# Expert weights in runs of 4 KB, the flip ahead of the copy of places, every second block's places turned by 8, in a one-layer hybrid decoder step

## The chip, the cores and the metric

One core of a Trainium2 chip runs the whole program. The metric is the device time of one execution in microseconds, the median of several. The engines are TensorE (PE; PEld is its weight load), VectorE (DVE), ScalarE (ACT), GpSimd (POOL) and SyncE (SP), which issues most transfers; 16 DMA engines carry them.

## What is computed

One layer for 1,024 prompt tokens, 16 meta tokens and 64 sample tokens, model width 1,024, all in float32: a mixer (gated DeltaNet heads beside Mamba-2 heads), a layer norm, a mixture of 32 experts, a second layer norm. The experts are what the change touches:

```python
g_val, g_idx = lax.top_k(softmax(hf @ router_g), 1)          # one of 4 groups
e_val, e_idx = lax.top_k(softmax(e_logits of that group), 2)  # 2 of its 8 experts
gate = g_val * e_val / sum(e_val)
...
def block(args):
    tok, e = args
    xb = h[tok]
    return (jax.nn.silu(xb @ w1[e]) * (xb @ w3[e])) @ w2[e]
y = zeros.at[slot_tok].add(out * slot_w[:, None])
x = layer_norm(ALPHA * x + y)
```

w1 and w3 are 1024 x 512 for each expert, w2 is 512 x 1024. The layer's output is needed for 1,088 tokens (the meta tokens' is not), so 2,176 pairs of token and expert are worked on.

## The kernel before

The program runs in stages, with a barrier of all engines between two: projections with their convolution (to about 440 us), the mixer's chunks, norms and router products (to about 850 us), the routing (852 to 885 us), the experts (to about 1455 us) and the last layer norm.

**Routing.** DVE finds each token's two experts and its place: a block is 96 tokens (BLK) of one expert, in three units of 32 (CG). Tokens fill a block from place 0 on. A product gives `listed`, one column per block with the token at each of its 96 places and its gate. Twelve small products with the identity (L2338) then copy `listed` to bank 3 so that place r*32+t of a block stands in unit r on partitions t, 32+t, 64+t and 96+t; DVE makes from it `slot` (L2461, the row number in DRAM: 4 times the token plus the partition's quarter) and `sgate` (L2462). An empty place gets a row number out of bounds and isn't transferred. The first three experts' weights are loaded meanwhile.

**Experts.** 32 experts give 33 blocks here, since one expert has more than 96 tokens. For each block n:

- POOL gathers three units of token rows into `xg` by indirect DMA (L2551), a quarter row of 256 numbers (1 KB) for each partition.
- DVE turns them over 32 by 32 (x_flip, L2676), takes the next block's row numbers (L2670), forms the gated product (gate, L2682, L2684) when ACT has made the tanh (L2637), copies output row numbers and gates of block n-1 (mark, L2689, L2690), and turns the hidden values over into `hT` (h_flip, L2696).
- TensorE runs 192 up products (L2583) in four quarters, then the 96 down products of block n-1 (L2599).
- ACT evicts the down products times the gate into `eo` (L2644), and POOL scatters `eo` by three indirect DMAs that add onto DRAM rows (L2558).

mark(n-1) and the eviction wait for the rows scattered from block n-2 to have landed (semaphore e_st), since both overwrite what these read. The down products of block n wait for the eviction of block n-1 and for h_flip(n). Each engine runs its own fixed order; semaphores join them.

**Weights.** Three sets of buffers. An expert has six loads of 1 MB: w13 in quarters q = 0 to 3 (`[P, 2, 4, 256]`, 8 KB in a partition), w2 in halves (`[P, 2, 1024]`, 8 KB). SP issues a quarter for expert n+3 when TensorE has finished that quarter of block n (e_up, L2498), and a half of w2 after the down products of its half (e_out, L2501). 198 such loads are made. In DRAM a partition's 8 KB lie together: one run of 8 KB for each partition.

**The last block.** Its down product is made with 512 columns and 96 rows (L2621) after the last h_flip, and kept in `eo_last`, which the last stage adds by token number (`listed`), not by scatter.

## Time and profile before

| | |
|---|---|
| median of 3 runs | 1500.67 us (1500.10 to 1501.69) |
| profiled execution, device time | 1500.76 us |
| its span, first to last instruction | 1498.8 us |
| mean granted TensorE clock | 0.972 of 2.4 GHz |
| busy: PE, PEld, DVE, ACT, POOL | 1391.8, 978.2, 669.8, 309.7, 570.4 us |
| DMA | 130,611 packets, 324.39 MB |

The stages can be told by the slices of the page, each 37.5 us: the expert stage is the long stretch with DMA at nine tenths. Times in the rows below count from the span's start. In a timeline row the bracket gives the time that the engine stood idle before the instruction and what released it; "issue" there is a wait for nothing that the profile shows.

### The profile page before, as it was taken

How to read it: one execution, taken by the hardware profiler on the slowest of the kernel's cores; microseconds unless marked ns; L12 is line 12 of the kernel's file. 1: busy time of each engine (PE TensorE's matmuls, PEld its weight loads, DVE VectorE, ACT ScalarE, POOL GpSimd, SP SyncE). 2: the span in 40 equal slices, each digit the busy share in tenths (PEclk: the TensorE clock that was granted, in tenths of full speed). 3: DMA queues.
4: the chain of work that ended last, by engine and by line, in shares of the span. 5: the costliest groups of instructions: out<-in, count | busy, mean ns of one | idle time of the engine just before them, and what ended most of it. 6: DMA issues, size and time to landing. Idle time of an engine off the chain costs nothing. (4 is left out here: it accounts for less than half of the span.)

```text
span 1498.8 us, 33453 instructions
## 1 busy us (share of the span) xinstructions
PE 1391.8 (93%) x13775; PEld 978.2 (65%) x13775; DVE 669.8 (45%) x1337; ACT 309.7 (21%) x843; POOL 570.4 (38%) x453
## 2 busy tenths in 40 slices
PE   8999999989998999999999579999999989999864
PEld 4688888866676677888777345666666656666531
DVE  3756888833325557766666441211211211111117
ACT  1311010122103444444442100101001000100015
POOL 4212424312223325554333113444544544445435
PEclk9999999999998999999999879999999999999987
DMA  6343233353136132221321499999999999999935
GB/s 245 88 110 96 62 89 89 75 172 95 64 95 246 71 99 110 79 87 65 113 92 43 161 419 362 392 396 399 400 395 402 399 392 394 396 395 392 372 92 213
DMA packets 130611, 324.39 MB, mean 216 GB/s; under 512 B 48528, under 2 KB 86876, under 8 KB 103912
## 3 DMA queue, kind: packets, MB, share of 16 engines
q1 hardware_dynamic: 110440, 300.59, 53.3%
q0 software_dynamic: 18944, 18.27, 5.6%
q10 hardware_dynamic: 1152, 4.52, 0.8%
q8 instruction: 48, 0.79, 0.2%
q14 instruction: 27, 0.22, 0.1%
HBM read 284.08 MB, written 47.74 MB: 221 GB/s over the span
## 5 line engine op out<-in xcount | busy, mean ns | idle before, releaser
L2583 PE MATMUL bank<-sb_arena 128*32 128x256 f32 x6336 | 354.6, 383 | 11.7 <-DVE sb_arena L2684 5.7
L2583 PEld LDWEIGHTS bank<-sb_arena 128*32 128x32 f32 x6336 | 229.6, 111 | 130.9 <-issue 15.6
L507 PE MATMUL bank<-sb_arena 128*128 128x276 f32 x1008 | 235.0, 396 | 0.0
L2558 POOL DMA_INDIRECT d_acc<-sb_arena,sb_oidx x96 | 152.0, 1583 | 198.1 <-ACT sb_arena L2644 169.5
L507 PEld LDWEIGHTS bank<-sb_arena 128*128 128x128 f32 x1008 | 191.4, 190 | 43.6
L2599 PE MATMUL bank<-sb_arena 128*32 128x256 f32 x3072 | 173.1, 380 | 11.9 <-ACT sb_arena L2644 11.3
L2599 PEld LDWEIGHTS bank<-sb_arena 128*32 128x32 f32 x3072 | 110.2, 110 | 71.4 <-ACT sb_arena L2644 14.4
L2551 POOL DMA_INDIRECT sb_arena<-d_x,sb_idx x105 | 108.8, 1036 | 114.4 <-DVE sb_idx L2670 50.9
L2689 DVE TENSOR_SCALAR sb_oidx<-sb_slot 128x3 int32 x32 | 5.6, 174 | 299.1 <-DMA d_acc<-sb_arena,sb_oidx 298.7
L2644 ACT ACTIVATE sb_arena<-bank,sb_arena 128x256 f32<-128x256 f32 x96 | 38.5, 472 | 415.6 <-DVE sb_arena L2690 410.9
L1267 PE MATMUL bank<-sb_arena 128*128 128x512 f32 (+1 forms) x256 | 119.8, 597 | 0.0
L2676 DVE STREAM_TRANSPOSE sb_arena<-sb_arena 128x768 f32<-128x768 f32 x34 | 33.3, 979 | 141.8 <-PE bank L2583 72.6
L585 DVE SCALAR_TENSOR_TENSOR sb_arena<-sb_arena 128x1040 f32<-128x1040 f32 x60 | 94.5, 1575 | 2.1
L1036 PE MATMUL bank<-sb_arena 128*128 128x384 f32 (+1 forms) x256 | 85.4, 486 | 6.0 <-DVE sb_arena L1814 6.0
L2126 POOL TENSOR_TENSOR sb_arena<-sb_arena,sb_mask 128x512 f32<-128x512 f32 x48 | 65.7, 1374 | 32.5 <-PE bank L1148 20.2
L1036 PEld LDWEIGHTS bank<-sb_arena 128*128 128x128 f32 x256 | 48.0, 194 | 37.1 <-DVE sb_arena L1814 6.9
L2103 POOL TENSOR_TENSOR sb_arena<-sb_arena,sb_phalf 128x4 f32<-128x4 f32 (+1 forms) x9 | 9.1, 1010 | 162.5 <-DVE sb_arena L1742 162.5
L458 PE MATMUL bank<-sb_arena 128*128 128x368 f32 x192 | 62.9, 489 | 6.7 <-DMA sb_arena<-xT 6.7
L1267 PEld LDWEIGHTS bank<-sb_arena 128*128 128x128 f32 (+1 forms) x256 | 42.8, 184 | 37.3 <-issue 36.7
L380 ACT ACTIVATE sb_arena<-sb_arena 128x1104 f32<-128x1104 f32 x20 | 22.5, 1125 | 206.2 <-DVE sb_arena L586 206.1
L1553 ACT ACTIVATE sb_arena<-bank 128x256 f32<-128x256 f32 (+1 forms) x102 | 38.6, 379 | 124.1 <-PE bank L1148 121.5
L1884 DVE TENSOR_TENSOR sb_arena<-sb_arena,bank 128x256 f32<-128x256 f32 (+1 forms) x102 | 41.3, 413 | 46.5 <-PE bank L1170 31.0
(385 smaller groups left out, 1835.6 us busy)
## 6 DMA issues: line engine op xcount, KB each, us to landing
sb_arena<-w SPq DMA_DIRECT2D x198, 1024.0 KB, 28.9
sb_arena<-w_conv SPq DMA_DIRECT2D x28, 512.0 KB, 4.8
sb_arena<-d_conv SPq DMA_DIRECT2D x7, 1792.0 KB, 7.3
d_conv<-sb_arena SPq DMA_DIRECT2D x22, 512.0 KB, 3.3
sb_arena<-d_gam SPq DMA_DIRECT2D x8, 768.0 KB, 5.5
d_x<-sb_arena SPq DMA_DIRECT2D x9, 512.0 KB, 2.6
sb_arena<-xT ACTq DMA_DIRECT2D x8, 552.0 KB, 9.7
sb_arena<-w_out SPq DMA_DIRECT2D x8, 512.0 KB, 7.7
```

What stands on the lines that cost most here:

```text
L458: last = e.matmul(bank[3 * r + s][:, 0:TN], wring[n % NV][:, k, :], xT[:, k, TN * s:TN * s + TN], start=(k == 0), stop=(k == KT - 1))
L507: last = e.matmul(bank[at + t][:, 0:HT // 2], weights[:, k, :], x[:, k, HT // 2 * t:HT // 2 * t + HT // 2], start=(k == 0), stop=(k == HK ...
L585: e.scalar_tensor_tensor(aP, raw[r][:, i:i + TP], convw[:, n, i:i + 1], aP, ALU.mult, ALU.add)
L1036: mm = e.matmul((D0, D1)[j % 2][:, 0:c1 - c0], gw[m % NSLOT][:, k, :], xT[:, k, c0:c1], start=(k == 0), stop=(k == KT - 1))
L1267: last = e.matmul((D0, D1)[half][0:m, :], mixT[:, k, 0:m], wo[:, k, half * 512:(half + 1) * 512], start=(k == 0), stop=(k == KT - 1))
L1553: e.activation(ys[0:n, h0:h0 + 2, 0:n], heads(bY)[0:n, 0:2, 0:n], ACT.Copy).then_inc(S[f"lv_ys{s}"], 1)
L1884: e.tensor_tensor(d, d, heads(bZ)[0:n, 0:2, 0:n], ALU.subtract).then_inc(S[f"lv_x{s}"], 1)
L2126: e.tensor_tensor(bt[level % 2][0:n, :, 0:n], at[0:n, :, 0:n], bc1(mk(i)[0:n, LV + level, 0:n], n, GH, n), ALU.mult).then_inc(S["lv_bt"], 1)
L2551: e.indirect_dma_start(xg[:, r, :], None, rows_in, bass.IndirectOffsetOnAxis(ap=idx[:, r:r + 1], axis=0), bounds_check=LAST_ROW, oob_is_er ...
L2558: e.indirect_dma_start(rows_out, bass.IndirectOffsetOnAxis(ap=oidx[:, r:r + 1], axis=0), eo[:, r, :], None, bounds_check=LAST_ROW, oob_is_ ...
L2583: mm = e.matmul(bank[UPB + r][j * CG:(j + 1) * CG, 0:2 * P], xgT[:, 2 * q + k, r * CG:(r + 1) * CG], w13[s][q][:, k, j, :], start=(q == 0 ...
L2599: mm = e.matmul(bank[OUT + r][j * CG:(j + 1) * CG, 0:256], hT[:, c, r * CG:(r + 1) * CG], w2[s][h][:, k, j * 256:(j + 1) * 256], start=(c ...
```

## The change

Four edits.

1. The weights' arrays in DRAM are rearranged: each MB is now two pieces of 128 partitions x 4 KB, and a load reads, for each partition, 4 KB from the first and 4 KB from the second piece. Bytes and destination are the same.
2. `listed` columns with an odd number are turned: in each unit the token at place t goes to place t + 8, modulo 32 (TURN). POOL builds a turned identity with two copies; the 12 small products become 24 of half the columns, even ones with the identity and odd ones with the turned one. One more product and an ACT copy turn the odd columns of `listed` itself, for the last block's token numbers. Odd and even columns mostly alternate from block to block.
3. In DVE's loop h_flip(b) comes ahead of mark(b-1).
4. Two semaphores for it.

```diff
-        "w13": np.stack([f["w1"][0], f["w3"][0]], 2).reshape(E, 4, 4, 2, CG, 2, 4, P).transpose(0, 2, 1, 4, 3, 6, 5, 7).reshape(E, 4, P, KT * 2 * P),
-        "w2": f["w2"][0].reshape(E, 4, 2, 2, CG, D).transpose(0, 2, 1, 4, 3, 5).reshape(E, 2, P, -1),
+        "w13": np.stack([f["w1"][0], f["w3"][0]], 2).reshape(E, 4, 4, 2, CG, 2, 4, P).transpose(0, 2, 3, 1, 4, 6, 5, 7).reshape(E, 4, 2, P, KT * P),
+        "w2": f["w2"][0].reshape(E, 4, 2, 2, CG, D).transpose(0, 2, 3, 1, 4, 5).reshape(E, 2, 2, P, D),
...
-                    e.dma_start(w13[s][q].rearrange("p k j n -> p (k j n)"), src).then_inc(W["w13" + "abcd"[q] + str(s)], 16)
+                    e.dma_start(w13[s][q].rearrange("p k j n -> p k (j n)"), src).then_inc(W["w13" + "abcd"[q] + str(s)], 16)
...
-                        load13(q, ex % NSET, a["w13"][ex, q])
+                        load13(q, ex % NSET, a["w13"][ex, q].rearrange("k p m -> p k m"))
...
+TURN = 8
...
+                units = ident[0:BLK, 0:BLK].rearrange("p (r t) -> p r t", r=NR)
+                e.tensor_copy(turned[:, :, 0:TURN], units[:, :, CG - TURN:CG])
+                e.tensor_copy(turned[:, :, TURN:CG], units[:, :, 0:CG - TURN]).then_inc(S["r_turn"], 1)
...
                 for r in range(NR):
                     for j in range(P // CG):
-                        last = e.matmul(bank[3][j * CG:(j + 1) * CG, r * 2 * NBMAX:(r + 1) * 2 * NBMAX].rearrange("p (a n) -> p a n", a=2), ident[0:BLK, r * CG:(r + 1) * CG],
-                                        listed[0:BLK, :, 0:NBMAX], start=True, stop=True)
+                        places = bank[3][j * CG:(j + 1) * CG, r * 2 * NBMAX:(r + 1) * 2 * NBMAX].rearrange("p (a n) -> p a n", a=2)
+                        for odd in range(2):
+                            last = e.matmul(columns(places, odd), turned[:, r, :] if odd else ident[0:BLK, r * CG:(r + 1) * CG],
+                                            columns(listed[0:BLK, :, 0:NBMAX], odd), start=True, stop=True)
                 last.then_inc(S["r_pe"], 1)
+                e.matmul(bank[4][0:BLK, 0:NBMAX].rearrange("p (a n) -> p a n", a=2), turned.rearrange("p r t -> p (r t)"),
+                         columns(listed[0:BLK, :, 0:NBMAX], 1), start=True, stop=True).then_inc(S["r_order"], 1)
...
+                e.wait_ge(S["r_order"], 1)
+                odd = listed[0:BLK, :, 0:NBMAX].rearrange("p a (n two) -> p a n two", two=2)[:, :, :, 1:2].rearrange("p a n x -> p a (n x)")
+                e.activation(odd, bank[4][0:BLK, 0:NBMAX].rearrange("p (a n) -> p a n", a=2), ACT.Copy)
...
                     gate(b)
+                    h_flip(b)
                     mark(e.snap(b - 1))
-                    h_flip(b)
```

DVE, in the loop over blocks, from the gated product to the end of the turn; first before (L2682 and L2684 gate, L2689 and L2690 mark, L2696 h_flip):

```order
L2682 SCALAR_TENSOR_TENSOR sb_arena<-sb_arena,bank 128x384
L2684 TENSOR_TENSOR sb_arena<-sb_arena,bank 128x384
L2660 ISA
L2660 TENSOR_LOAD sb_order
L2660 ISA x2
L2688 ISA
L2689 ISA
L2689 TENSOR_SCALAR sb_oidx<-sb_slot 128x3
L2690 REGISTER_ALU
L2690 TENSOR_SCALAR sb_arena<-sb_sgate 128x3
L2695 REGISTER_ALU
L2696 STREAM_TRANSPOSE sb_arena<-sb_arena 128x384
```

and after, where the lines are 17 further down (L2713 is h_flip, L2706 and L2707 are mark):

```order
L2699 SCALAR_TENSOR_TENSOR sb_arena<-sb_arena,bank 128x384
L2701 TENSOR_TENSOR sb_arena<-sb_arena,bank 128x384
L2712 REGISTER_ALU
L2713 STREAM_TRANSPOSE sb_arena<-sb_arena 128x384
L2677 ISA
L2677 TENSOR_LOAD sb_order
L2677 ISA x2
L2705 ISA
L2706 ISA
L2706 TENSOR_SCALAR sb_oidx<-sb_slot 128x3
L2707 REGISTER_ALU
L2707 TENSOR_SCALAR sb_arena<-sb_sgate 128x3
```

The flip moved from the last place to that right behind the gated product, so it stands ahead of the register work and both copies of mark.

TensorE, at the end of the routing; first before (L2338 makes the copies of places in bank 3):

```order
L2333 MATMUL bank<-sb_arena 96x108 x18
L2338 MATMUL bank<-sb_listed,sb_ident 32x108 x12
L2303 UNCONDITIONAL_BRANCH
```

and after (L2350 with the identity for even columns and with the turned one, in the arena, for odd columns, L2353 for `listed` itself):

```order
L2338 MATMUL bank<-sb_arena 96x108 x18
L2350 MATMUL bank<-sb_listed,sb_ident 32x54
L2350 MATMUL bank<-sb_listed,sb_arena 32x54
L2350 MATMUL bank<-sb_listed,sb_ident 32x54
L2350 MATMUL bank<-sb_listed,sb_arena 32x54
...
L2350 MATMUL bank<-sb_listed,sb_arena 32x54
L2353 MATMUL bank<-sb_listed,sb_arena 96x54
L2305 UNCONDITIONAL_BRANCH
```

Twelve products of 108 columns became 24 of 54, and one of 54 columns and 96 rows came behind them.

SP, in the expert stage, where the weights' loads stand; first before:

```order
L2498 DMA sb_arena<-w 128x2048 x8
L2501 DMA sb_arena<-w 128x2048 x2
L2498 DMA sb_arena<-w 128x2048 x4
L2501 DMA sb_arena<-w 128x2048 x2
L2498 DMA sb_arena<-w 128x2048 x4
```

and after:

```order
L2515 DMA sb_arena<-w 128x2x1024 x8
L2518 DMA sb_arena<-w 128x2x1024 x2
L2515 DMA sb_arena<-w 128x2x1024 x4
L2518 DMA sb_arena<-w 128x2x1024 x2
L2515 DMA sb_arena<-w 128x2x1024 x4
```

Number and order of the loads are as before; each is now 128 x 2 pieces of 1,024 numbers.

## Rows read from the trace of the kernel before

**Rows 1.** page, 40 slices of 37.5 us: DMA busy tenths, then GB/s.

```profile
DMA  6343233353136132221321499999999999999935
GB/s 245 88 110 96 62 89 89 75 172 95 64 95 246 71 99 110 79 87 65 113 92 43 161 419 362 392 396 399 400 395 402 399 392 394 396 395 392 372 92 213
```

**Rows 2.** timeline, SP's issues of expert weights: start us, us, engine, line, what, count.

```profile
932.41 8.10 SPq L2498 DMA_DIRECT2D sb_arena<-w  x4
947.95 8.10 SPq L2498 DMA_DIRECT2D sb_arena<-w  x4
```

**Rows 3.** timeline, one block: start us, us, engine, line, what, [idle before <-releaser].

```profile
1111.79 0.17 DVE L2689 TENSOR_SCALAR sb_oidx<-sb_slot 128x3 int32 x1 [11.26 <-DMA d_acc<-sb_arena,sb_oidx]
1113.70 5.39 PE L2599 MATMUL bank<-sb_arena 128*32 128x256 f32 x96 [1.21 <-ACT sb_arena L2644]
1117.39 1.58 POOL L2558 DMA_INDIRECT d_acc<-sb_arena,sb_oidx  x1 [0.30 <-issue]
```

**Rows 4.** source view of L2498 in 930:1000, then twice of 1300:1400 (durations in ns).

```profile
DMA to landing us min/median/max: 8.2/12.8/16.3
...
L2498 SPq DMA_DIRECT2D sb_arena<-w x22: 333/2662/8355, 1299.6 to 1395.2; - x22
DMA to landing us min/median/max: 29.0/31.3/35.5
```

**Rows 5.** timeline, TensorE near the last experts.

```profile
1389.27 2.32 PEld L2583 LDWEIGHTS bank<-sb_arena 128*32 128x32 f32 x48 [0.37 <-DMA sb_arena<-w]
1395.38 5.56 PE L2599 MATMUL bank<-sb_arena 128*32 128x256 f32 x96 [0.55 <-DMA sb_arena<-w]
...
1400.80 2.33 PEld L2583 LDWEIGHTS bank<-sb_arena 128*32 128x32 f32 x44 [0.34 <-issue]
1407.07 9.87 PE L2583 MATMUL bank<-sb_arena 128*32 128x256 f32 x146 [3.45 <-issue]
```

**Rows 6.** DMA view of 856:872 (8 KB runs), then of 1462:1468 (4 KB runs).

```profile
DMA packets 940, 6.78 MB, mean 424 GB/s; under 512 B 112, under 2 KB 112, under 8 KB 112
...
DMA packets 679, 2.45 MB, mean 409 GB/s; under 512 B 80, under 2 KB 80, under 8 KB 679
```

**Rows 7.** windows: busy of PE, PEld, DVE, ACT, POOL; PEclk, DMA share, GB/s.

```profile
470.00:475.00 5.00, 3.34 (x27) 3.05 (x25) 4.97 (x9) 0.77 (x2) 5.00 (x5) 1.00 1.02 412
1415.00:1420.00 5.00, 5.00 (x97) 3.01 (x92) 2.19 (x4) 0.49 (x1) 2.70 (x3) 1.00 0.96 319
1420.00:1425.00 5.00, 5.00 (x100) 3.04 (x96) 0.00 (x0) 0.00 (x0) 2.08 (x3) 1.00 0.75 248
1425.00:1430.00 5.00, 5.00 (x100) 3.04 (x96) 0.82 (x3) 1.20 (x3) 1.69 (x2) 1.00 0.52 200
1430.00:1435.00 5.00, 5.00 (x100) 3.04 (x96) 2.03 (x4) 0.49 (x1) 3.52 (x4) 1.00 0.53 136
1435.00:1440.00 5.00, 3.05 (x53) 1.61 (x46) 0.99 (x4) 0.60 (x2) 2.09 (x2) 1.00 0.13 34
```

**Rows 8.** DMA view of 905:1400: packets, MB, share of 16 engines.

```profile
q1 hardware_dynamic: 24589, 179.12, 88.4%
q0 software_dynamic: 16481, 16.16, 14.7%
```

**Rows 9.** timeline, end of the routing stage.

```profile
883.26 0.76 PE L2338 MATMUL bank<-sb_listed,sb_ident 96*32 96x108 f32 x24 [0.72 <-DVE sb_listed L2458]
```

**Rows 10.** timeline, end of the expert stage and start of the last.

```profile
1432.32 5.55 PE L2599 MATMUL bank<-sb_arena 128*32 128x256 f32 x94
1438.94 0.17 DVE L2689 TENSOR_SCALAR sb_oidx<-sb_slot 128x3 int32 x1 [3.77 <-DMA d_acc<-sb_arena,sb_oidx]
1439.82 7.11 PE L2621 MATMUL bank<-sb_arena 128*96 128x512 f32 x16 [1.95 <-DVE sb_arena L2696]
1442.61 1.00 POOL L2551 DMA_INDIRECT sb_arena<-d_x,sb_idx  x1 [4.12 <-PE bank L2621]
...
1456.42 4.65 SPq L2746 DMA_DIRECT2D sb_arena<-d_acc  x9
```

More of the change, by code:

```diff
@@ L2273, in program @@
         bf = A(P, 2, NTT)
+        turned = A(BLK, NR, CG)
         rowi = sb("rowi", [P, E], I32)
@@ L2292, in program @@
         eo = R(P, NR, 256)
-        sem("r_in", "r_v", "r_sub", "r_exp", "r_pe", "r_pf", "r_ohb")
+        sem("r_in", "r_v", "r_sub", "r_exp", "r_pe", "r_pf", "r_ohb", "r_turn", "r_order")
         def t4(t):
@@ L2308, in _ @@
                     for q in range(4):
-                        e.dma_start(w13[s][q].rearrange("p k j n -> p (k j n)"), a["w13"][s, q]).then_inc(W["w13" + "abcd"[q] + str(s)], 16)
+                        e.dma_start(w13[s][q].rearrange("p k j n -> p k (j n)"), a["w13"][s, q].rearrange("k p m -> p k m")).then_inc(W["w13" + "abcd"[q] + str(s)], 16)
                     for h in range(2):
-                        e.dma_start(w2[s][h].rearrange("p k n -> p (k n)"), a["w2"][s, h]).then_inc(W["w2" + "ab"[h] + str(s)], 16)
+                        e.dma_start(w2[s][h], a["w2"][s, h].rearrange("k p m -> p k m")).then_inc(W["w2" + "ab"[h] + str(s)], 16)
                 e.wait_ge(S["r_in"], 16)
@@ L2334, in _, with columns @@
                 last.then_inc(S["r_pe"], 1)
+                e.wait_ge(S["r_turn"], 1)
                 e.wait_ge(S["r_sub"], 6)
+                def columns(ap, odd):
+                    return ap.rearrange("p a (n two) -> p a n two", two=2)[:, :, :, odd:odd + 1].rearrange("p a n x -> p a (n x)")
                 for r in range(NR):
                     for j in range(P // CG):
-                        last = e.matmul(bank[3][j * CG:(j + 1) * CG, r * 2 * NBMAX:(r + 1) * 2 * NBMAX].rearrange("p (a n) -> p a n", a=2), ident[0:BLK, r * CG:(r + 1) * CG],
-                                        listed[0:BLK, :, 0:NBMAX], start=True, stop=True)
+                        places = bank[3][j * CG:(j + 1) * CG, r * 2 * NBMAX:(r + 1) * 2 * NBMAX].rearrange("p (a n) -> p a n", a=2)
+                        for odd in range(2):
+                            last = e.matmul(columns(places, odd), turned[:, r, :] if odd else ident[0:BLK, r * CG:(r + 1) * CG],
+                                            columns(listed[0:BLK, :, 0:NBMAX], odd), start=True, stop=True)
                 last.then_inc(S["r_pe"], 1)
+                e.matmul(bank[4][0:BLK, 0:NBMAX].rearrange("p (a n) -> p a n", a=2), turned.rearrange("p r t -> p (r t)"),
+                         columns(listed[0:BLK, :, 0:NBMAX], 1), start=True, stop=True).then_inc(S["r_order"], 1)
             @block.gpsimd
             def _(e):
+                units = ident[0:BLK, 0:BLK].rearrange("p (r t) -> p r t", r=NR)
+                e.tensor_copy(turned[:, :, 0:TURN], units[:, :, CG - TURN:CG])
+                e.tensor_copy(turned[:, :, TURN:CG], units[:, :, 0:CG - TURN]).then_inc(S["r_turn"], 1)
                 e.memset(xg, 0.0)
@@ L2497, in load13 @@
                 def load13(q, s, src):
-                    e.dma_start(w13[s][q].rearrange("p k j n -> p (k j n)"), src).then_inc(W["w13" + "abcd"[q] + str(s)], 16)
+                    e.dma_start(w13[s][q].rearrange("p k j n -> p k (j n)"), src).then_inc(W["w13" + "abcd"[q] + str(s)], 16)
                 def load2(h, s, src):
-                    e.dma_start(w2[s][h].rearrange("p k n -> p (k n)"), src).then_inc(W["w2" + "ab"[h] + str(s)], 16)
+                    e.dma_start(w2[s][h], src).then_inc(W["w2" + "ab"[h] + str(s)], 16)
                 def first_down(ex):
@@ L2505, in first_down @@
                         e.wait_ge(S["e_out"], 2 * (ex - NSET) + h + 1)
-                        load2(h, ex % NSET, a["w2"][ex, h])
+                        load2(h, ex % NSET, a["w2"][ex, h].rearrange("k p m -> p k m"))
                 for ex in range(NSET, E):
@@ L2518, in later13 @@
                 def later13(q, ex):
-                    load13(q, UP_SET, a["w13"][bass.ds(ex, 1), q].rearrange("x p m -> p (x m)"))
+                    load13(q, UP_SET, a["w13"][bass.ds(ex, 1), q].rearrange("x k p m -> p (x k) m"))
                 def later2(h, s, ex):
-                    load2(h, s, a["w2"][bass.ds(ex, 1), h].rearrange("x p m -> p (x m)"))
+                    load2(h, s, a["w2"][bass.ds(ex, 1), h].rearrange("x k p m -> p (x k) m"))
                 with e.Fori(E, last + 1) as b:
```

## The prediction

> **What bounds the kernel now.** I read the page's slices first. From about 855 to 1420 us, the expert stage, the DMA engines stand at nine tenths in every slice and move 362 to 419 GB/s [rows 1]. TensorE is nearly as busy there, so the share of busy time names two candidates and decides nothing. Three further readings do.
>
> First, TensorE's own pace. SP issues an expert's next four weight loads as TensorE finishes the quarters of a block; early in the stage these groups lie 15.54 us apart [rows 2]. That is a block's pace when nothing is late. From the first quarter of block 2 (932.41) to that of block 31 (about 1403.5, a quarter of 2.7 us after the start at 1400.80 [rows 5]) it is 471.1 us for 29 blocks, 16.24 us each.
>
> Second, what costs that 0.7 us. In one block I see DVE's copy of the output places (L2689) wait 11.26 us for the rows scattered a block earlier; ACT's eviction comes behind it, POOL's three scatters behind that, and TensorE's down product waits 1.21 us [rows 3]. The last of the next scatters is issued at 1117.39 and must land before the next copy: a loop in which the landing of scattered rows takes most of a block's time.
>
> Third, how late the weights are. From issue to landing a load takes 12.8 us at 930 to 1000 and 31.3 us at 1300 to 1400, and by then an issue lasts up to 8355 ns, so SP stands before a full queue [rows 4]. Demand is above supply all the way: the lead of the buffers is being used up. It is gone at 1389, where TensorE waits 0.37, then 0.55 us for weights, and starts block 31 at 1400.80 after another short stop [rows 5]. So **the weights' delivery sets the end**; all that makes TensorE wait earlier only moves its arrival at that point. Behind it lies one stop of 3.45 us that is no weight's (the straight code after the loop), which gives deliveries some 2 us of slack at the very end.
>
> Which delivery? The share of the DMA engines falls 0.96, 0.75, 0.52, 0.53, 0.13 between 1415 and 1440 [rows 7] while the last loads are still awaited. The 16 engines end at different times: against 1.03, the mean of the stage (88.4% and 14.7% [rows 8]), up to about 1438 the missing share sums to 0.4 + 1.4 + 2.6 + 2.5 + 2.6 = 9.5 us. An average engine is done 9.5 us before the slowest, and a load lands with the slowest one. Its extra work can only be gathered and scattered rows (14.7% of DMA time), since weights are dealt out evenly.
>
> **Runs of 4 KB.** Same bytes, twice the packets. The trace has both sizes with nothing else in the queues: 424 GB/s with 8 KB, 409 with 4 KB [rows 6], and 412 in another stretch whose runs are 4 KB [rows 7]. A load of 1.0486 MB thus takes 2.473 us against 2.545 (at 412) or 2.564 (at 409): +0.072 or +0.091. 198 loads are made; the first 22 come before a backlog exists (their delay fits in idle moments of the queue), and about 12 land after TensorE takes block 31. For 164 loads that is +11.8 or +14.9 us at the end. I take 11.8, the longer-mixed stretch. From below: no row shows 4 KB weights interleaved with scatters, where per-packet cost might overlap; 0. From above: 14.9. A gain of rate is excluded: same bytes, at least the same fixed work per packet.
>
> What the shorter run does give: if a scattered row takes turns with one weight packet, it now waits behind half the bytes. Of the 11.26 us that DVE waits [rows 3] some 4 would go (estimate: the rows of three scatters, 24 on a full engine, each behind 4 KB less, which is half of the 0.31 us that 8 KB need at a sixteenth of 424 GB/s), the loop falls below 15.54 us and TensorE's 1.21 us waits vanish. This I cost at nothing, since what is late next is the weights: TensorE reaches the end of its lead around block 20 instead of 29 and waits there for the same deliveries.
>
> The Trainium skill (DMA: Bandwidth & Descriptors, Queues, rings and completion order) says that a DMA engine alternates between its queues a packet at a time; that speaks for this change, and the wait of 11.26 us fits it. By it alone, with the weights early enough, the pace would be 15.54 us, the third rival below.
>
> **Turning by 8.** If the slowest engine got only the average, 9.5 us would go; if another becomes as full, 0. Tokens fill a block from its first place, so of each unit of 32 the first places are the fullest. I assume that four neighbouring places go to a fixed pair of engines. With the experts' token counts that the reference's inputs give (36 to 98, 66 a block), the eight groups of four hold 289, 273, 264 ... 190 tokens in the first 29 blocks, mean 244. Turned by two groups in every second block, the fullest holds 283: groups 0 and 1 are relieved, and group 2 is fullest now. The excess falls from 45 to 39, 13%; 13% of 9.5 us is **-1.3 us**.
>
> The Trainium skill (same page, The descriptor swizzle) has engine 0 write partitions 0 to 3 and 32 to 35, which is this assumption; the trace's views don't name engines.
>
> **The extra routing.** POOL copies twice at its stage's start; the weights already load there at 856 [rows 6], and the products that need the copies start at 883.26 [rows 9]. TensorE makes 24 small products in place of 12, recorded as 24 in 0.76 us [rows 9]: +0.55 us before DVE may copy the slots. ACT's rewrite of the list runs beside DVE's two copies. Everything behind shifts, also the start of the backlog: **+0.6 us**.
>
> **The flip ahead of the copy.** In the loop h_flip no longer waits for scattered rows. Its reader is the down product of the next turn, a whole up product away, so nothing is gained; the copy now stands behind the flip's 0.6 us, but can't help before the down product of the block before has ended, which is what the flip waits for. 0 in the loop. After the last block it counts: the copy waits until 1438.94 for scattered rows, the flip follows and the last product starts at 1439.82; the product before it starts at 1432.32 and takes 5.55 us in the records, its last instruction leaving near 1437.5, so a flip at once starts it near 1438.2. POOL's last gather waits for that product (1442.61), then come three scatters, their landing and the next stage at 1456.42 [rows 10]: **-1.6 us**. If POOL were held by something else, 0.
>
> **Sum.** 11.8 + 0.6 - 1.3 - 1.6 = +9.5 us against the profiled execution (1500.76 us, span 1498.8; the median shown is 1500.67): **1510.3 us**, 0.6% slower.
>
> **Rivals.**
> A. The slowest engine is relieved fully and 4 KB costs nothing under load. For: the 9.5 us are real. Against: a neighbour group is nearly as full, and 424 against 409. Time: 1500.8 + 0.6 - 1.6 - 9.5 = 1490.3. Chance 0.13.
> B. 4 KB costs nothing next to scatters (or the runs are merged again into 8 KB packets, so that the change doesn't do what it says): 1500.8 + 0.6 - 1.3 - 1.6 = 1498.5; with a third of the price 1502. Chance 0.16.
> C. The weights are no bound; the loop of scattered rows is, and shorter runs take it away. It decides only if TensorE never waits for weights before block 31. Gain 29 x 0.70 = 20.3 us: 1500.8 - 20.3 - 1.0 = 1479.5. Against: the waits of 0.37 and 0.55 us, and landing times that rise all along. Chance 0.05.
> D. Worse: 4 KB costs 14.9 us and more beside scatters, and TensorE, now waiting in every block from 20 on, falls to half clock near the end: the 146 products from 1407.07 take 9.87 us where 96 take 5.39 elsewhere [rows 3, 5], 1.7 us more, and it could come twice. 1510.3 + 3.1 + 3.4 = 1516.8, up to 1520. Chance 0.08.
> Forecast, 1503 to 1516: 0.58 with its own spread.
>
> **How the numbers follow.** About 0.2% (3 us) is what a measurement of this kernel can tell from no change: below 1497.7 faster, above 1503.7 slower. Faster: A, C and a little of B, 0.19. Same: most of B, 0.15. Slower: 0.66. The range leaves out A, C and the top of D: 1496 to 1517.
>
> **What would show it.** Right: in the expert stage 4 KB packets, GB/s a little lower while the share stays at 1.03; issue groups 15.5 us apart until about block 19 and then 17.5 to 18 us; waits of TensorE on weights in a dozen blocks, few on ACT; DVE's copy waiting several us less; the flip no longer behind it, and last product to next stage as before. Wrong: an end of the last weight load before 1438, GB/s above 400 at a full share, or groups that stay at 15.5 us to the end. The turn is seen in the tail: a missing share near 8 us is my case, near 0 is A.

## The result and the profile after

| | median us | all runs | profiled execution | its span |
|---|---|---|---|---|
| before, same chip | 1501.18 | 1500.1 to 1504.1 (4) | 1500.76 | 1498.8 |
| after | 1515.16 | 1512.36 to 1517.52 (4) | 1517.52 | 1515.5 |

The ratio is 1.0089 [1.0065, 1.0113]: 13.4 us slower, by the interval 9.8 to 17.0. The forecast was 1510.3, with a range of 1496 to 1517.

The stage's rate comes first. The DMA view of 856:872 of the kernel after, with nothing but weights in the queues, then of 905:1400 (packets, MB, rate, packets under a size; then packets, MB and share of the engines by queue):

```profile
DMA packets 1718, 6.58 MB, mean 411 GB/s; under 512 B 111, under 2 KB 111, under 8 KB 1718
...
DMA packets 61267, 189.23 MB, mean 382 GB/s; under 512 B 9434, under 2 KB 16966, under 8 KB 61260
...
q1 hardware_dynamic: 44916, 173.20, 89.1%
q0 software_dynamic: 16344, 15.93, 14.7%
```

The same view of 905:1400 of the kernel before:

```profile
DMA packets 41078, 195.41 MB, mean 395 GB/s; under 512 B 9589, under 2 KB 17142, under 8 KB 19206
```

The packets are 4 KB now. Alone they run at 411 GB/s where 8 KB ran at 424 [rows 6], 3.1% less; next to the rows it is 382 against 395, 3.3% less, at nearly the same busy share (103.8% for both queues together, 103.1% in [rows 8]). The slices of the page say the same, 376 to 394 for most of the stage where [rows 1] has 392 to 402:

```profile
DMA  6343233362226123322211699999999999999935
GB/s 242 90 112 88 61 99 77 74 200 68 66 94 246 61 98 112 112 94 85 94 42 70 261 367 358 388 381 394 385 387 389 376 385 388 382 382 382 378 78 212
```

SP's issues of expert weights in the timeline of the kernel after, at the start of the stage and later (start, us, queue, line, what, count):

```profile
932.97 8.48 SPq L2515 DMA_DIRECT2D sb_arena<-w  x4
948.86 8.47 SPq L2515 DMA_DIRECT2D sb_arena<-w  x4
...
1012.16 12.86 SPq L2515 DMA_DIRECT2D sb_arena<-w  x4
...
1250.21 12.84 SPq L2515 DMA_DIRECT2D sb_arena<-w  x4
...
1268.28 8.59 SPq L2515 DMA_DIRECT2D sb_arena<-w  x4
```

The first groups are 15.89 us apart (15.54 in [rows 2]), the last two 18.07. Between them the queue has filled: a group takes SP 12.86 us to issue at 1012 already, where in the kernel before that begins near 1137. TensorE's blocks start 15.7 to 15.9 us apart up to block 18 and 17.5 to 18.5 us apart from block 19 to block 31.

What moved inside a block is seen best in groups. Here the view by lines of 905:1400 of the kernel before: the down products of TensorE, their weight loads, and DVE's copy of the output places (count, then busy and mean ns of one, then the idle time before the group and what ended it).

```profile
L2599 PE MATMUL bank<-sb_arena 128*32 128x256 f32 x2868 | 160.9, 380 | 11.9 <-ACT sb_arena L2644 11.3 <-DMA sb_arena<-w 0.6
L2599 PEld LDWEIGHTS bank<-sb_arena 128*32 128x32 f32 x2872 | 103.2, 110 | 67.1 <-ACT sb_arena L2644 14.4 <-issue 5.1 <-DMA sb_arena<-w 0.4
L2689 DVE TENSOR_SCALAR sb_oidx<-sb_slot 128x3 int32 x29 | 5.1, 174 | 276.8 <-DMA d_acc<-sb_arena,sb_oidx 276.4 <-issue 0.4
```

The same groups of the kernel after, with the weight loads of the up products (L2600; the same group of the kernel before, L2583, has 0.8 us behind weights):

```profile
L2616 PE MATMUL bank<-sb_arena 128*32 128x256 f32 x2784 | 164.1, 380 | 12.9 <-DMA sb_arena<-w 12.9
L2600 PEld LDWEIGHTS bank<-sb_arena 128*32 128x32 f32 x5726 | 229.7, 110 | 100.6 <-issue 22.3 <-DMA sb_arena<-w 9.2
L2616 PEld LDWEIGHTS bank<-sb_arena 128*32 128x32 f32 x2784 | 116.5, 110 | 53.4 <-issue 12.5 <-DMA sb_arena<-w 10.0
L2706 DVE TENSOR_SCALAR sb_oidx<-sb_slot 128x3 int32 x29 | 4.9, 169 | 10.3 <-issue 10.3
```

DVE waited 276 us for scattered rows over 29 blocks, 9.5 a block; now it waits for none. The down products waited 11.3 us for ACT's eviction, which stands behind that copy, and 0.6 us for weights; now they wait 12.9 us for weights and none for ACT. The weight loads say the same: 14.4 us behind ACT and 1.2 behind DMA before, none and 19.2 us now. One wait has taken the place of the other, and the new one is the longer. A block of the kernel after, from its timeline, answers to [rows 3]:

```profile
1114.76 5.47 PE L2616 MATMUL bank<-sb_arena 128*32 128x256 f32 x96
...
1120.27 0.58 DVE L2713 STREAM_TRANSPOSE sb_arena<-sb_arena 128x384 f32<-128x384 f32 x1 [2.75 <-PE bank L2616]
1121.20 0.17 DVE L2706 TENSOR_SCALAR sb_oidx<-sb_slot 128x3 int32 x1 [0.36 <-issue]
```

The 11.26 us ahead of the copy and the 1.21 us ahead of the products are gone; the flip stands ahead of the copy and waits for TensorE alone.

TensorE near the last experts, in the timeline of the kernel after, beside [rows 5]:

```profile
1395.14 2.80 PE L2616 MATMUL bank<-sb_arena 128*32 128x256 f32 x48 [0.27 <-DMA sb_arena<-w]
...
1410.18 2.80 PE L2616 MATMUL bank<-sb_arena 128*32 128x256 f32 x48 [0.92 <-DMA sb_arena<-w]
1413.63 2.80 PE L2616 MATMUL bank<-sb_arena 128*32 128x256 f32 x48 [0.65 <-DMA sb_arena<-w]
1416.26 1.24 PE L2600 MATMUL bank<-sb_arena 128*32 128x256 f32 x17
1422.38 9.90 PE L2600 MATMUL bank<-sb_arena 128*32 128x256 f32 x132 [4.88 <-issue]
```

The next block's up products start at 1416.26, 15.5 us after the 1400.80 of [rows 5]. The stop behind the loop is 4.88 us where it was 3.45. The windows, of the start of block 31 and of the tail as in [rows 7]:

```profile
1420.00:1425.00 5.00, 2.62 (x28) 1.50 (x31) 0.00 (x0) 0.00 (x0) 0.69 (x1) 0.58 1.00 394
1425.00:1430.00 5.00, 5.00 (x76) 3.07 (x72) 0.00 (x0) 0.00 (x0) 4.08 (x4) 0.73 1.02 392
...
1435.00:1440.00 5.00, 5.00 (x100) 3.31 (x96) 2.01 (x5) 0.21 (x1) 1.63 (x2) 1.00 1.05 388
1440.00:1445.00 5.00, 5.00 (x93) 3.02 (x86) 0.77 (x3) 1.21 (x3) 3.09 (x3) 1.00 0.54 211
1445.00:1450.00 5.00, 5.00 (x98) 3.80 (x94) 0.00 (x0) 0.00 (x0) 3.12 (x2) 1.00 0.46 91
1450.00:1455.00 5.00, 5.00 (x100) 3.81 (x95) 2.19 (x4) 0.49 (x1) 1.08 (x1) 1.00 0.05 13
```

The end of the stage in the timeline answers to [rows 10]:

```profile
1456.46 7.11 PE L2638 MATMUL bank<-sb_arena 128*96 128x512 f32 x16 [0.67 <-DVE sb_arena L2713]
...
1456.76 0.17 DVE L2706 TENSOR_SCALAR sb_oidx<-sb_slot 128x3 int32 x1 [0.35 <-issue]
...
1473.08 4.50 SPq L2763 DMA_DIRECT2D sb_arena<-d_acc  x9
```

The last product waits 0.67 us in place of 1.95 (the parts below tell what that is due to), and the last stage follows it after 16.62 us, as before (16.60).

### The profile page after: what moved, and what is told of

The parts are those of the page before. It is cut to its first block and busy times, and to the rows that moved or that the text cites. A ratio compares the mean times of both kernels' runs of the same rounds, so it can differ in the third digit from the quotient of the medians.

```text
span 1515.5 us, 33509 instructions
## 1 busy us (share of the span) xinstructions
PE 1404.2 (93%) x13801; PEld 1010.4 (67%) x13801; DVE 672.5 (44%) x1337; ACT 311.5 (21%) x844; POOL 570.2 (38%) x455
## 5 line engine op out<-in xcount | busy, mean ns | idle before, releaser
L2600 PE MATMUL bank<-sb_arena 128*32 128x256 f32 x6336 | 372.1, 382 | 13.5 <-issue 5.4
L2600 PEld LDWEIGHTS bank<-sb_arena 128*32 128x32 f32 x6336 | 252.2, 110 | 124.5 <-issue 33.0
L2616 PE MATMUL bank<-sb_arena 128*32 128x256 f32 x3072 | 181.0, 380 | 14.5 <-DMA sb_arena<-w 14.5
L2616 PEld LDWEIGHTS bank<-sb_arena 128*32 128x32 f32 x3072 | 127.4, 110 | 60.4 <-issue 13.9
L2654 ACT ACTIVATE sb_arena<-bank 128x384 f32<-128x384 f32 x33 | 16.2, 492 | 307.8 <-PE bank L2600 307.8
L2127 POOL TENSOR_TENSOR sb_arena<-sb_arena,sb_mask 128x512 f32<-128x512 f32 x48 | 65.8, 1376 | 28.1 <-PE bank L1149 15.5
L2713 DVE STREAM_TRANSPOSE sb_arena<-sb_arena 128x384 f32<-128x384 f32 x33 | 19.1, 579 | 108.0 <-PE bank L2616 83.4
```

Of the source, the lines that this page charges most:

```text
L2127: e.tensor_tensor(bt[level % 2][0:n, :, 0:n], at[0:n, :, 0:n], bc1(mk(i)[0:n, LV + level, 0:n], n, GH, n), ALU.mult).then_inc(S["lv_bt"], 1)
L2600: mm = e.matmul(bank[UPB + r][j * CG:(j + 1) * CG, 0:2 * P], xgT[:, 2 * q + k, r * CG:(r + 1) * CG], w13[s][q][:, k, j, :], start=(q == 0 ...
L2616: mm = e.matmul(bank[OUT + r][j * CG:(j + 1) * CG, 0:256], hT[:, c, r * CG:(r + 1) * CG], w2[s][h][:, k, j * 256:(j + 1) * 256], start=(c ...
```

## The experiments

All times are medians; each kernel was timed against the kernel before on its chip. The column "lands" is when the last expert load has landed on its slowest DMA engine in the profiled execution, and "first" when its fastest engine was done with it, both from the trace's landing records. "Last product" is the start of the product after the last block. Up to five of a load's sixteen landing records are missing in a trace; by the packets, the last weights are in at most 1.3 us later than "lands". "Profiled" is the time of the execution that the three columns come from; it lies up to 4.7 us from the median, so that a microsecond or two between two rows of these columns says nothing.

| kernel | us | ratio to before | profiled | first | lands | last product |
|---|---|---|---|---|---|---|
| before | 1501.2 | | 1500.76 | 1415.6 | 1438.2 | 1439.8 |
| 4 KB alone | 1513.65 | 1.0086 [1.0061, 1.0111] | 1517.53 | 1442.7 | 1455.0 | 1456.3 |
| turn by 8 alone | 1501.46 | 1.0010 [0.9994, 1.0026] | 1505.25 | 1419.3 | 1442.1 | 1444.8 |
| flip alone | 1499.50 | 0.9993 [0.9978, 1.0008] | 1501.61 | 1417.6 | 1439.1 | 1440.9 |
| turn by 8, flip | 1499.55 | 0.9997 [0.9978, 1.0015] | 1504.22 | 1418.6 | 1440.8 | 1443.1 |
| turn by 16, flip | 1499.51 | 0.9987 [0.9969, 1.0004] | 1499.54 | 1414.5 | 1434.7 | 1439.1 |
| reversed, flip | 1501.27 | 0.9999 [0.9983, 1.0015] | 1498.72 | 1422.5 | 1428.3 | 1438.8 |
| after | 1515.16 | 1.0089 [1.0065, 1.0113] | 1517.52 | 1441.3 | 1453.0 | 1456.5 |
| reversed, flip, 4 KB | 1508.00 | 1.0040 [1.0026, 1.0053] | 1509.11 | 1440.6 | 1445.8 | 1448.6 |
| reversed, flip, w2 alone in 4 KB | 1497.41 | 0.9973 [0.9959, 0.9987] | 1497.41 | 1427.9 | 1433.4 | 1436.4 |
| turn by 8, flip, w2 alone in 4 KB | 1504.73 | 1.0037 [1.0024, 1.0051] | 1503.12 | 1423.9 | 1440.2 | 1442.9 |
| reversed, flip, w13 alone in 4 KB | 1503.65 | 1.0015 [1.0003, 1.0027] | 1505.22 | 1434.1 | 1440.6 | 1444.5 |
| reversed, flip, two scatters | 1485.77 | 0.9890 [0.9871, 0.9909] | 1488.08 | 1418.1 | 1424.7 | 1430.3 |
| 2 KB alone | 1545.10 | 1.0288 [1.0261, 1.0316] | 1547.16 | | | |

### The parts alone

**4 KB runs alone**, in the kernel before (the DRAM layout of both weights follows, a half of each partition's run at a time):

```
-  e.dma_start(w13[s][q].rearrange("p k j n -> p (k j n)"), src)
+  e.dma_start(w13[s][q].rearrange("p k j n -> p k (j n)"), src)
...
-  e.dma_start(w2[s][h].rearrange("p k n -> p (k n)"), src)
+  e.dma_start(w2[s][h], src)
```

> The kernel before with the 4 KB weight runs alone. Theory (weights' delivery sets the end, and a 4096-byte packet costs more than half of an 8192-byte one): the last weight load lands 12 to 16 us later than in the profile before, and the time rises by 12 to 15 us, to 1513 to 1516 us. A rise nearer 15 says that the price of the shorter runs was sized too low (72 ns a load) and not another term. Rival (the 4 KB runs are free and the extra routing or the flip costs the time): within 3 us of the kernel before.

Measured: 1.0086, so 12.9 us (9.2 to 16.7). The whole loss is here. The view by lines of 905:1400 of this kernel:

```profile
L2599 PE MATMUL bank<-sb_arena 128*32 128x256 f32 x2784 | 163.7, 380 | 12.1 <-DMA sb_arena<-w 11.9
L2689 DVE TENSOR_SCALAR sb_oidx<-sb_slot 128x3 int32 x29 | 5.1, 174 | 44.4 <-DMA d_acc<-sb_arena,sb_oidx 43.7 <-issue 0.8
```

DVE's wait for scattered rows falls from 276.4 to 43.7 us by the shorter runs alone, without turn or flip, and the down products' wait for weights rises from 0.6 to 11.9. Most of the fall has nothing to do with late weights: up to 1200 us, before TensorE waits for any, it is 153.1 against 27.1 us over 16 blocks, 7.9 us a block. The last product, too, waits no longer than in the kernel after, though the flip stands where it was:

```profile
1456.28 7.11 PE L2621 MATMUL bank<-sb_arena 128*96 128x512 f32 x16 [0.67 <-DVE sb_arena L2696]
```

A second place where the shorter runs cost time was not in the forecast. The timeline at the change of stage shows SP with the last of the first 18 loads, DVE's last routing step, and TensorE as the expert stage begins:

```profile
872.34 11.43 SPq L2309 DMA_DIRECT2D sb_arena<-w  x4
882.67 0.33 DVE L2462 TENSOR_SCALAR sb_sgate<-bank 128x162 f32<-128x162 f32 x1
883.81 4.75 SPq L2311 DMA_DIRECT2D sb_arena<-w  x2
890.99 5.45 PE L184 MATMUL bank<-sb_mask,sb_ident 128*128 128x512 f32 x7 [8.80 <-PEq L149]
```

SP stands before a full queue and issues its last load until 888.56, 5.6 us after DVE is done; in the kernel before it had finished at 876.50, ahead of DVE, and the stage followed DVE's last step by 2.5 us. So the stage lies some 5 us further behind DVE's last step than it did, and the first expert starts at 902.5 where it was 899.3. The kernel after has the same hold, 4.2 us (SP issues until 885.65, DVE is done at 881.48), but there DVE was done earlier and the first expert starts at 899.5. Of the 16.8 us by which the last load lands later (1455.0 against 1438.2; 12 to 16 were expected), some 3 are there from the start in this execution, and the rest goes with the slower rate.

**Turn by 8 alone** (the routing's extra products and copies with it; 8 KB runs, the flip where it was):

```
+TURN = 8
...
+                e.tensor_copy(turned[:, :, 0:TURN], units[:, :, CG - TURN:CG])
+                e.tensor_copy(turned[:, :, TURN:CG], units[:, :, 0:CG - TURN]).then_inc(S["r_turn"], 1)
```

> The kernel before with the turn by 8 and its routing alone, 8 KB runs, the flip where it was. Theory: the excess of the fullest group of places falls by 13% only, -1.3 us, and the extra routing costs 0.6 to 4 us (SP's issue of the first loads holds the start of the stage): between -1 and +3 us of the kernel before. Rival (the slowest DMA engine is fully relieved): -9 us.

Measured: +1.5 us (-0.9 to +3.9). The load lands no earlier (1442.1), and the fastest engine is still some 23 us ahead of the slowest. The turn by 8 doesn't relieve the slowest engine: the missing share of the DMA engines up to the last landing, summed as in the forecast, is 11.2 us here and 10.6 us with the flip beside it, where the kernel before has 9.3.

**The flip alone:**

```
-                    mark(e.snap(b - 1))
                     h_flip(b)
+                    mark(e.snap(b - 1))
```

> The kernel before with the flip ahead of the copy of places alone. Theory: nothing in the loop, and at the end the last down product starts 1.3 to 1.6 us earlier: -1.6 us, near 1499. Rivals: 0, if the last gather on POOL is held by something else; or a loss in the loop if the copy of places, now 0.6 us later, holds the scatters back.

Measured: -1.1 us (-3.3 to +1.2), which no more than allows the 1.6. The end of the stage in its timeline:

```profile
1440.27 0.58 DVE L2696 STREAM_TRANSPOSE sb_arena<-sb_arena 128x384 f32<-128x384 f32 x1 [3.87 <-PE bank L2599]
1440.90 7.11 PE L2621 MATMUL bank<-sb_arena 128*96 128x512 f32 x16 [1.80 <-DVE sb_arena L2696]
...
1441.20 0.17 DVE L2689 TENSOR_SCALAR sb_oidx<-sb_slot 128x3 int32 x1 [0.35 <-DMA d_acc<-sb_arena,sb_oidx]
```

The flip no longer stands behind the scattered rows, but it now waits for TensorE, and the last product still waits 1.80 us. What keeps the end of the down product back there isn't settled.

**Turn and flip with 8 KB runs** (the changed kernel with only the layout of the weights undone):

```
-  e.dma_start(w13[s][q].rearrange("p k j n -> p k (j n)"), src)
+  e.dma_start(w13[s][q].rearrange("p k j n -> p (k j n)"), src)
...
-  e.dma_start(w2[s][h], src)
+  e.dma_start(w2[s][h].rearrange("p k n -> p (k n)"), src)
```

> The changed kernel with the 8 KB runs back: turn by 8 and flip. Theory: the three parts add up, so this is the kernel before with -1.3, -1.6 and +0.6 to +4 us: 1498 to 1502, and the 4 KB runs alone are the whole loss. Rival (the 4 KB runs interact with the turned list): this one is also slower than the kernel before by 5 us or more.

Measured: 0.9997, no difference. Here the last product waits 0.70 us (1.85 with the turn alone), so the flip does bring some 1.2 us in this pair. The three parts measured alone add up: 12.9 + 1.5 - 1.1 = 13.3 us, against 13.4 for the whole change.

### Is it the packets?

**2 KB runs** in the kernel before (each partition's 8 KB cut in four in DRAM, as the 4 KB runs are cut in two):

```
-  e.dma_start(w13[s][q].rearrange("p k j n -> p (k j n)"), src)
+  e.dma_start(w13[s][q].rearrange("p k (u j) n -> p (k u) (j n)", u=2), src)
...
-  e.dma_start(w2[s][h].rearrange("p k n -> p (k n)"), src)
+  e.dma_start(w2[s][h].rearrange("p k (u n) -> p (k u) n", u=2), src)
```

> The kernel before with weight runs of 2 KB, a double dose of the suspected cost. Theory (each packet has a fixed cost; halving 8 KB to 4 KB cost 13 us): twice as many packets are added again, so some 39 us against the kernel before, near 1540, or more if a 2 KB packet takes more than half of a 4 KB one by a larger share. Rival (the 13 us come from the interleaving of 4 KB packets with the rows and not from packets): about the same as with 4 KB, 1514, or less.

Measured: 1.0288, 43.2 us. The DMA view of 905:1400:

```profile
DMA packets 97171, 177.88 MB, mean 359 GB/s; under 512 B 8993, under 2 KB 16089, under 8 KB 97163
```

For the 164 loads of the forecast's count an engine has 164 x 8 packets more with 4 KB runs and 164 x 24 more with 2 KB runs. So a packet costs 12.9 us / 1312 = 9.8 ns in the first step and 43.2 us / 3936 = 11.0 ns over both: within the noise, one price for each packet. The stretch with nothing but weights in the queues says so without rows, waits or another bound. The DMA view of 856:872 of this kernel:

```profile
DMA packets 2962, 6.21 MB, mean 388 GB/s; under 512 B 96, under 2 KB 96, under 8 KB 2906
```

A load of 1.0486 MB takes 2.473 us at 424 GB/s (8 KB runs), 2.551 at 411 (4 KB) and 2.703 at 388 (2 KB), which is 9.8 ns for each of 8 more packets and 9.6 ns for each of 24. The rival, that the loss comes from interleaving with the rows, is out.

### Is it the slowest engine?

**Turn by 16** in place of 8 (flip, 8 KB runs):

```
-TURN = 8
+TURN = 16
```

> Turn by 16 in place of 8, flip ahead, 8 KB weight runs. By the experts' counts the fullest group of four places then holds 265 tokens over the first 29 blocks against a mean of 244, so the excess is 21 where it was 45 (39 with 8). Theory (the slowest DMA engine ends late because of the rows of its places, 9.5 us): 55% of 9.5 us go, -5.2, with +0.8 for the routing and -1.1 for the flip: 1495 us. Rival (the DMA engines' uneven ends have another cause, such as the order in which they are served): no change against the turn by 8, 1499.5.

**Reversed groups:** in every second block the eight groups of four places of each unit stand in reverse order.

```
-                e.tensor_copy(turned[:, :, 0:TURN], units[:, :, CG - TURN:CG])
-                e.tensor_copy(turned[:, :, TURN:CG], units[:, :, 0:CG - TURN]).then_inc(S["r_turn"], 1)
+                for g in range(CG // 4):
+                    last = e.tensor_copy(turned[:, :, 4 * g:4 * g + 4], units[:, :, CG - 4 * g - 4:CG - 4 * g])
+                last.then_inc(S["r_turn"], 1)
```

> In every second block the groups of four places stand in reverse order in each unit in place of a turn by 8, flip ahead, 8 KB weight runs. Two blocks then give each group nearly the same count (289 + 190, 273 + 212, 264 + 228, 253 + 241: 479 to 494 for two passes), so the excess of the fullest is about 3 in place of 45. Theory: nearly all of the 9.5 us goes, -9, with +0.8 and -1.1: 1491 us, and in the last 20 us of the expert stage all DMA engines end within some 2 us. If only the size of that term was wrong, the tail is level but the time falls less, since the scatter loop (16.24 against 15.54 us a block) or the stop behind the loop decides next. Rival as for the turn by 16: 1499.5.

Measured: 1499.51 and 1501.27, where 1495 and 1491 were expected, so neither gains. Yet the deliveries moved the way of the theory. With the turn by 16 the last load lands at 1434.7, reversed at 1428.3, 9.9 us earlier than before, and its fastest engine is only 5.8 us ahead where it was 22.6. The windows of the reversed version:

```profile
1420.00:1425.00 5.00, 5.00 (x99) 3.33 (x94) 0.58 (x1) 0.00 (x0) 2.03 (x2) 1.00 1.01 331
1425.00:1430.00 5.00, 5.00 (x100) 3.33 (x96) 0.29 (x2) 1.20 (x3) 0.20 (x1) 1.00 0.30 90
1430.00:1435.00 5.00, 5.00 (x100) 3.33 (x96) 2.19 (x4) 0.49 (x1) 4.39 (x3) 1.00 0.35 40
```

The engines work at a full share to 1425 and then stop together, where [rows 7] falls over 20 us. So the uneven ends do come from the order of places. That four neighbouring places go to a fixed pair of engines fits this, but isn't shown by itself, as the views don't name engines and no run turned by less than four. The Trainium skill (DMA: Bandwidth & Descriptors, The descriptor swizzle) has that map; by that rule the reversal should level the engines, and the trace agrees. But TensorE starts its blocks as in the kernel before, block 30 at 1384.0 in both, and the last product at 1438.8 (1439.8 [rows 10]). The view by lines of 905:1400 of the reversed version shows what holds it:

```profile
L2617 PE MATMUL bank<-sb_arena 128*32 128x256 f32 x2880 | 164.5, 379 | 4.7 <-ACT sb_arena L2662 4.6
L2707 DVE TENSOR_SCALAR sb_oidx<-sb_slot 128x3 int32 x29 | 4.9, 170 | 189.3 <-DMA d_acc<-sb_arena,sb_oidx 188.9 <-issue 0.4
```

No wait for weights is left in these groups, nor in those of TensorE's weight loads; DVE waits 6.5 us a block for scattered rows and TensorE for ACT behind it. With 8 KB runs the loop of scattered rows holds most blocks from about the 12th on at 16.0 to 16.9 us, also when the weights are early.

**Two scatters in place of three** on that version (the rows of a block's third unit are not added to the output):

```
                 def scatter(n):
-                    for r in range(NR):
+                    for r in range(NR - 1):
...
-                    e.wait_ge(S["e_st"], 48 * n + 16)
+                    e.wait_ge(S["e_st"], 32 * n + 16)
```

> The reversed groups, the flip and 8 KB runs, with two scatters for each block in place of three: the rows of the third unit of a block are evicted but not added to the output (that part of the computation is left out). In the version with three the deliveries were 10 us early and the time did not fall. Theory (the loop of scattered rows holds the blocks there): the loop is shorter by the rows of one scatter, over 2 us, the waits of 0.4 to 1.4 us ahead of the down products vanish, the blocks come 15.54 us apart to the end, and the time falls by the 0.5 us a block that the blocks from 1085 on lie above that pace: 10 to 18 us, 1483 to 1491. Rival (TensorE or the routing sets it, not the loop): within 3 us of 1501.3.

Measured: 0.9890 against 0.9999, 16 us. In the profiled executions it is 10.6 us (1498.72 and 1488.08): the last product starts 8.5 us earlier, the last stage follows it 3.0 us sooner, as one scatter less is to land, and that stage took 1.0 us longer. Its view by lines of 905:1400:

```profile
L2617 PE MATMUL bank<-sb_arena 128*32 128x256 f32 x2880 | 169.6, 379 | 0.9 <-issue 0.6 <-DMA sb_arena<-w 0.3
L2707 DVE TENSOR_SCALAR sb_oidx<-sb_slot 128x3 int32 x30 | 5.1, 170 | 10.7 <-issue 10.7
```

DVE's wait is gone and the blocks come 15.5 to 15.9 us apart up to block 28. The load lands 3.6 us earlier as well, since there are fewer rows to move, but the 9.9 us that the reversal won for it had brought nothing: the loop was the bound. **So the kernel before had two paths of nearly equal length**: the scatter loop, and the deliveries right behind it. That the deliveries would bind at once if the loop alone were shortened wasn't run with 8 KB runs; it is read from the last load, which lands 1.6 us ahead of the last product, and from the mixed version with the turn by 8 below.

### Two paths, priced against each other

**Reversed groups with 4 KB runs** (the changed kernel with the three lines of the reversal, as above, in place of the turn's two):

> The changed kernel (4 KB runs, flip ahead) with the reversed groups in place of the turn by 8. Theory: terms add, so the gain of the reversed order over the turn by 8 is the same as with 8 KB runs (some 8 us by the forecast's 9.5 us): 1515.2 - 8 = 1507. Rival (4 KB packets already level the engines, their spread having been 13 us in place of 23 in the loop): gain near 0.

Measured: 1508.00, 7.2 us below the changed kernel, where the same edit on 8 KB runs brought nothing. With 4 KB runs the loop is short and the deliveries are the bound, and relieving the slowest engine pays. The expected 1507 came true, though its premise, the same gain with 8 KB runs, did not.

**4 KB runs for w2 alone**, reversed (against the reversed version with 8 KB runs):

```
-  e.dma_start(w2[s][h].rearrange("p k n -> p (k n)"), src)
+  e.dma_start(w2[s][h], src)
```

> The reversed groups and the flip with 8 KB runs for w13 (four loads of six) and 4 KB runs for w2 (two of six). With reversed groups and 8 KB runs the last weight load landed at 1428.3, 10 us ahead of the last product, and the blocks were held by the landing of scattered rows instead. Theory (two paths of nearly equal length, deliveries and the loop of scattered rows; shorter runs lengthen the first and shorten the second): deliveries grow by a third of 13 us, 4.3, which the slack takes, and the loop gains at most a third of what all-4 KB runs gave it (16.1 to 15.85 us a block over 20 blocks), so 1498 to 1501, at or slightly below the all-8 KB version, and below 1508.0 of the all-4 KB one. Rival (the deliveries alone set the end): 1501.3 + 4.3 = 1505.6.

**The same with the turn by 8** (the same edit on the version with turn by 8, flip and 8 KB runs):

> The changed kernel (turn by 8, flip) with 8 KB runs for w13 and 4 KB runs for w2 alone. Theory (two paths): with the turn by 8 the deliveries have no slack (last weight load at 1440.8 with 8 KB runs, 1453.0 with 4 KB), so a third of the shorter runs costs about a third of the whole: 1499.5 + 4.3 = 1503.8, while the reversed groups took the same runs at a gain. Rival (4 KB runs for w2 are good by themselves, whatever the order of places): 1496 to 1498.

**4 KB runs for w13 alone**, reversed (against the reversed version with 8 KB runs):

```
-  e.dma_start(w13[s][q].rearrange("p k j n -> p (k j n)"), src)
+  e.dma_start(w13[s][q].rearrange("p k j n -> p k (j n)"), src)
```

> The reversed groups and the flip with the mix the other way round: 4 KB runs for w13 (four loads of six), 8 KB for w2. Theory (two paths, deliveries at a cost that grows with the number of added packets): two thirds of the deliveries' cost, 8.7 us on a last load at 1428.3 gives 1437, which uses up the slack of 10 us; the time lies between the two neighbours, 1497.4 (w2 short) and 1508.0 (all short), near 1502. Rival (any mix is as good as the other): 1497.4.

Measured: 1497.41, 1504.73 and 1503.65. The forecasts of the two-path theory were 1498 to 1501 (the measured time is 0.6 us below that), 1503.8 and 1502; those of the rivals, 1505.6, 1496 to 1498 and 1497.4, fail in all three. The view by lines of 905:1400 of the first:

```profile
L2617 PE MATMUL bank<-sb_arena 128*32 128x256 f32 x2880 | 168.8, 379 | 3.7 <-DMA sb_arena<-w 2.1 <-issue 1.4
L2707 DVE TENSOR_SCALAR sb_oidx<-sb_slot 128x3 int32 x30 | 5.5, 184 | 97.5 <-DMA d_acc<-sb_arena,sb_oidx 96.7 <-issue 0.7
```

A third of the loads in short runs takes DVE's wait from 188.9 to 96.7 us (from 92.1 to 49.2 up to 1200 us, where no weights are late) and TensorE's wait for ACT away; the deliveries land 5.1 us later, which the slack from the reversal pays for. This version is **faster than both kernels**: 0.9973 [0.9959, 0.9987], 4.1 us under the kernel before and about 18 under the changed one. Its interval overlaps slightly with that of the reversed version with 8 KB runs, so the gain over that one isn't settled.

## Why the prediction was near in size, and where it was wrong

The range held the result; the sum was 3.9 us too low: 1.1 from the runs, 2.2 from the turn and its routing, 0.5 from the flip, each within the interval of its own measurement, though the sum itself lies just below the 9.8 us at which the interval of the whole begins. That the sum came so near was in part luck: it was built on deliveries as the only bound, and it held because in this kernel they were level with the real one.

- **"The weights' delivery sets the end": wrong for the kernel before.** It was read from rising landing times and two waits of 0.37 and 0.55 us. The reversal took 9.9 us off the deliveries and nothing off the time. In the kernel before the loop of scattered rows set the pace, with the deliveries level behind it. The forecast had the loop in view, priced at 0.7 us a block, and put it second: rival C, worth 20.3 us, got a chance of 0.05. Without the third scatter the time fell by 16. Rival C had the bound right and the outcome wrong, since shorter runs lengthen the other path. The error did no harm to the sum, because a path that is level takes on an added cost from its first microsecond; it would have been worth 9 us to anyone who built rival A, forecast at 1490.3: its like, the reversal with 8 KB runs, came out at 1501.3.
- **4 KB runs, +11.8: mechanism right, size within the noise.** They cost 12.9 (9.2 to 16.7). The term took 424 against 412 GB/s, so 2.9% more time for a load; next to rows it was 395 against 382, 3.4% more, which would have made the term 13.8. And "the first 22 come before a backlog exists" was wrong: SP stood before a full queue at the change of stage already and issued for 5.6 us after DVE's last step (888.56 against 883.00; 4.2 us in the kernel after).
- **What shorter runs give the loop, costed at nothing: right.** DVE's waits fell from 276.4 to 43.7 us by the runs alone, 8.0 us a block (7.9 in the blocks before any weights were late) where 4 were estimated, and TensorE came to wait for weights from block 19 on, at a pace of 17.5 to 18.5 us (17.5 to 18 forecast). The forecast 15.5 us before that was 15.7 to 15.9. Those 0.3 us a block cost nothing, as the weights were late afterwards; their cause is open. They appear in the kernels in which DVE hardly waits for rows (two scatters, or w13 in 4 KB), and not in the two with w2 alone in 4 KB.
- **The turn by 8, -1.3, and its routing, +0.6: too hopeful.** Together they measured +1.5 (-0.9 to +3.9). The forecast took a missing share near 8 us in the tail as its sign, and the kernel after shows 8.4 (up to 1453, against a full share of 1.05). But by the same sum the kernel with 4 KB runs alone, without any turn, has 8.0, and with 8 KB runs the turn has 11.2 and 10.6 where the kernel before has 9.3 (the forecast's 9.5 with the last window counted whole). So no relief is shown, and the sign didn't tell the cases apart. In the kernel before, held by the loop, relief of the slowest engine would have been worth nothing; with 4 KB runs it pays, as the reversal's 7.2 us show, but the turn by 8 brings none. The routing's share wasn't told apart.
- **The flip, -1.6: not additive.** Alone it measured -1.1 (-3.3 to +1.2). In its own trace the idle time ahead of the last product fell only from 1.95 to 1.80 us, and beside the turn from 1.85 to 0.70. In the kernel after it is 0.67, but it is 0.67 with the 4 KB runs alone as well: they take away the wait for rows that the flip was to step around, so the forecast counted in the sum a gain that its own shorter runs had already taken.
- **Rival D** named a stop and half clock near the end. The stop behind the loop grew from 3.45 to 4.88 us (3.90 with the 4 KB runs alone), and the windows 1420:1425 and 1425:1430 show a granted clock of 0.58 and 0.73 of full speed, so the lower level, 1.2 GHz, in a part of each; the products at that place took 9.90 us for 132, where it was 9.87 for 146. This is at most a microsecond or two, and was there before as well.

## What to carry to other kernels

When two paths are level, each change that lengthens one shows in full and each that shortens one shows not at all: before relieving a resource, ask what the next one costs, and relieve both in one version. A landing time that rises all along says that a queue fills, not that anyone waits; who waits is read from the groups by line (here DVE's 276 us for scattered rows, against 0.6 us of TensorE for weights). Here shorter packets cost their own queue throughput and took waiting off what shared the engines with it, and it paid to shorten them on a third of the loads alone. And two terms that cure the same wait may not both be counted.

## What the runs showed of the hardware beyond the forecast

- A packet of weights cost a fixed 9.8 to 11.0 ns next to other traffic, and 9.6 to 9.8 ns with nothing but weights in the queues.
- Halving the runs cut the wait for scattered rows by more than half: 276.4 to 43.7 us, and a third of the loads in 4 KB halved it (188.9 to 96.7). The Trainium skill (DMA: Bandwidth & Descriptors, Queues, rings and completion order) has the engines go round their queues by packets; by that rule, the direction agrees, and the runs give the size.
- With 4 KB runs SP stood before a full queue from about 1012 on, with 8 KB runs from about 1137, and the fastest engine was 12 us ahead of the slowest instead of 23. In the kernel before, the last load landed 29.5 us after its issue at 1408.7; in the kernel after, 20.1 us after its issue at 1432.9. This fits a queue that takes fewer loads when their runs are shorter, so that an engine can't run as far ahead; what the queue's limit counts isn't shown.
